# Attention scores of two neighbouring head groups, issued in turns from opposite row halves

**Profiler page.** How to read it: one execution, slowest core, us unless ns; L and a number is a source line. 1 busy time by engine, 2 the same in 40 slices (tenths; PEclk the granted TensorE clock), 3 DMA queues, 4 the chain that set the end, 5 groups by cost and what they waited for, 6 DMA issues and landing times. The chain is left out here.

```text
span 2206.9 us, 32856 instructions
## 1 busy us (share of the span) xinstructions
PE 2128.5 (96%) x13074; PEld 1835.4 (83%) x13074; DVE 1442.9 (65%) x2148; ACT 891.7 (40%) x1396; POOL 178.1 (8%) x251
## 2 busy tenths in 40 slices
PE   5999999999999999999999999999999999999998
PEld 3777767888888887788886998998888998898997
DVE  3487585664567766237967676875696775566764
ACT  3222374432342222235326555444455444444443
POOL 3422000010010000004310001000100000000000
PEclk9999999999999999999999999999999999999999
DMA  8544301333326666234420564776633666543663
GB/s 286 162 142 128 112 6 58 89 93 105 123 86 182 187 207 221 92 115 131 132 86 21 162 190 151 238 222 204 179 115 89 190 194 199 153 133 111 194 202 124
DMA packets 428653, 320.81 MB, mean 145 GB/s; under 512 B 25925, under 2 KB 379702, under 8 KB 428502
## 3 DMA queue, kind: packets, MB, share of 16 engines
q1 hardware_dynamic: 425408, 310.52, 46.6%
q0 software_dynamic: 2656, 8.03, 1.3%
q10 hardware_dynamic: 438, 0.17, 0.0%
HBM read 317.62 MB, written 1.05 MB: 144 GB/s over the span
## 5 line engine op out<-in xcount | busy, mean ns | idle before, releaser
L344 DVE TENSOR_TENSOR split<-raw,split 128x1024 fp32r<-128x1024 f32 (+1 forms) x382 | 459.6, 1208 | 368.1 <-ACT split L341 367.1
L355 PE MATMUL PS<-HH,split 128*128 128x256 f32 (+1 forms) x1752 | 585.0, 334 | 4.0 <-DVE HL L2212 1.7
L357 PE MATMUL PS<-HH,split 128*128 128x256 f32 (+1 forms) x1752 | 573.7, 327 | 0.0
L356 PE MATMUL PS<-HL,split 128*128 128x256 f32 (+1 forms) x1752 | 573.5, 327 | 0.0
L341 ACT ACTIVATE split<-raw 128x1024 fp32r<-128x1024 f32 (+1 forms) x382 | 389.5, 1034 | 363.0 <-PE PS L357 325.6
L355 PEld LDWEIGHTS PS<-HH,split 128*128 128x128 f32 x1752 | 329.1, 188 | 42.5 <-issue 10.2
L356 PEld LDWEIGHTS PS<-HL,split 128*128 128x128 f32 x1752 | 329.3, 188 | 31.2 <-issue 1.0
L357 PEld LDWEIGHTS PS<-HH,split 128*128 128x128 f32 x1752 | 329.0, 188 | 31.3
L355 PE MATMUL PS<-HH,apart 128*128 128x256 f32 x800 | 228.7, 286 | 16.9 <-DVE HL L495 11.7
L356 PE MATMUL PS<-HL,apart 128*128 128x256 f32 x800 | 224.8, 281 | 0.0
L357 PE MATMUL PS<-HH,apart 128*128 128x256 f32 x800 | 224.6, 281 | 0.0
(11 more groups left out here) (340 smaller groups left out, 3076.6 us busy)
## 6 DMA issues: line engine op xcount, KB each, us to landing
raw<-in_w_in_dram SPq DMA_DIRECT2D x120, 512.0 KB, 4.2
raw<-in_w_ffn_in_dram SPq DMA_DIRECT2D x88, 512.0 KB, 4.8
raw<-in_l_w_gate_up_dram SPq DMA_DIRECT2D x88, 512.0 KB, 3.9
G<-in_w_mod_dram SPq DMA_DIRECT2D x82, 512.0 KB, 4.0
raw<-in_w_ffn_out_dram SPq DMA_DIRECT2D x44, 512.0 KB, 3.5
raw<-in_l_w_down_dram SPq DMA_DIRECT2D x44, 512.0 KB, 4.6
raw<-in_l_w_in_dram SPq DMA_DIRECT2D x28, 512.0 KB, 3.9
raw<-in_w_attn_out_dram SPq DMA_DIRECT2D x16, 512.0 KB, 4.0
```

The source lines that it names most:

```text
L344: eng.tensor_tensor(c["low"], c["raw"], c["high"].bitcast(F32), ALU.subtract).then_inc(low_done, 1)
L355: pe.matmul(out, a[0], b[0], start=first, stop=False)
L356: pe.matmul(out, a[0], b[1], start=False, stop=False)
L357: return pe.matmul(out, a[1], b[0], start=False, stop=last)
```

**Old kernel.**

- Time, median of 3: 2223.32 us (2216.64 to 2223.63)
- Span of the profiled execution: 2206.9 us
- TensorE matmul / weight load busy: 96% / 83%
- VectorE / ScalarE busy: 65% / 40%
- Granted TensorE clock, mean: 0.991
- First layer's attention, 1641 to 1694 us: 53 us: TensorE 49.50, VectorE 36.83, ScalarE 32.27 us
- Second layer's attention, 1968 to 2002 us: 34 us: TensorE 31.56, VectorE 22.06, ScalarE 20.46 us

**Task.**

```python
def dsa_mixer(proj, pos):          # layer 0: 12 heads, 4 key heads
    q, k, v, qi, ki, wi, qm = _split(proj, A_SIZES)
    ...
    s = jnp.einsum('bqkgd,bqskd->bqkgs', qg, k_sel, ...) * scale
    p = jax.nn.softmax(jnp.where(valid, s, NEG), axis=-1)
    o = jnp.einsum('bqkgs,bqskd->bqkgd', p, v_sel.astype(jnp.float32))
    ...
def dilated_mixer(proj, pos):      # layer 1: 4 heads, three dilation patterns, merged by their sums
    ...
def memory_attention(qm, mem, g_mem, w_mem_kv):   # both layers: 4 heads on 256 memory tokens
    ...
    s = jnp.einsum('bshd,bmhd->bhsm', q, kv[:, :, 0], ...) * (HEAD_DIM ** -0.5)
    p = jax.nn.softmax(s, axis=-1)
    o = jnp.einsum('bhsm,bmhd->bshd', p, kv[:, :, 1].astype(jnp.float32))
...
def hybrid_layer(x, mem, pos, layer_idx, ...):
    ...
    x = x + jnp.concatenate([mix, mo], axis=-1) @ w_out
    x = x + swiglu_ffn(rms_norm_2(x, norm_ffn), w_gate_up, w_down)
    return x
```

**Change tried.**

`score(i)` becomes `score_two(i)`, called in even turns. It opens the banks of groups i and i+1 first, and then issues their matmuls alternately, one of each half. The scores of group i are issued in turn i or i-1 and no longer in turn i-2; the transposes move from one to two turns behind the turn number, the value products from two to three. ScalarE's copies to ET and VectorE's division follow by a turn. The buffers of SM and ET stay as they are.

```diff
-            def score(i):
+            def score_two(i):
+
                 if i == 0:
                     wait_queries(True)
                 elif i == own_first:
                     wait_queries(False)
-                for m, one in enumerate(gs[i][3]):
-                    ps = T.open((L + "s", i, m), s_banks)
-                    for c, q, k, w in one:
-                        ins = pe.matmul(ps[:, c:c + w], q, k, start=True, stop=True)
-                    T.close(ins, (L + "s", i, m))
+                left = []
+                for x in (i, i + 1):
+                    mine = []
+                    for m, one in enumerate(gs[x][3]):
+                        ps = T.open((L + "s", x, m), s_banks)
+                        mine += [(ps, c, q, k, w, (L + "s", x, m) if n == len(one) - 1 else None) for n, (c, q, k, w) in enumerate(one)]
+                    left.append(mine)
+                for n in range(max(len(mine) for mine in left)):
+                    for mine in left:
+                        if n < len(mine):
+                            ps, c, q, k, w, done = mine[n]
+                            ins = pe.matmul(ps[:, c:c + w], q, k, start=True, stop=True)
+                            if done:
+                                T.close(ins, done)
...
-            score(0)
-            score(1)
-            for i in range(len(gs) + 2):
-                if i + 2 < len(gs):
-                    score(i + 2)
-                if 1 <= i <= len(gs):
-                    g = gs[i - 1]
-                    pe.wait_ge(S(L + "exps"), sum(len(x[1]) for x in gs[:i]))
+            for i in range(len(gs) + 3):
+                if i % 2 == 0 and i < len(gs):
+                    score_two(i)
+                if 2 <= i <= len(gs) + 1:
+                    g = gs[i - 2]
+                    pe.wait_ge(S(L + "exps"), sum(len(x[1]) for x in gs[:i - 1]))
...
-                if i >= 2:
-                    g = gs[i - 2]
+                if i >= 3:
+                    g = gs[i - 3]
...
 # ScalarE
-            for i in range(len(gs) + 1):
+            for i in range(len(gs) + 2):
                 if i < len(gs):
...
-                if i >= 1:
-                    bs = blocks_of(gs[i - 1])
-                    if i >= 3:
-                        wait_result(act, (L + "o", i - 3))
+                if i >= 2:
+                    bs = blocks_of(gs[i - 2])
+                    if i >= 4:
+                        wait_result(act, (L + "o", i - 4))
...
 # VectorE
-            for i in range(len(gs) + 3):
+            for i in range(len(gs) + 4):
...
-                if i >= 3:
-                    take_o(i - 3)
+                if i >= 4:
+                    take_o(i - 4)
```

More of the change, by code:

```diff
@@ L2505, in _ @@
                         if b % 4 == 0:
-                            ps = T.open((L + "pt", i - 1, b // 4), PT_BANKS)
+                            ps = T.open((L + "pt", i - 2, b // 4), PT_BANKS)
                         c = n * g[2] + kb * P
-                        ins = pe.transpose(ps[:, b % 4 * P:(b % 4 + 1) * P], SM[:, (i - 1) % 3, c:c + P], ident[:, :])
+                        ins = pe.transpose(ps[:, b % 4 * P:(b % 4 + 1) * P], SM[:, (i - 2) % 3, c:c + P], ident[:, :])
                         if b == len(bs) - 1 or b % 4 == 3:
-                            T.close(ins, (L + "pt", i - 1, b // 4))
+                            T.close(ins, (L + "pt", i - 2, b // 4))
                 if e == 0 and i < MEM_STEPS:
                     next_memory(i)
-                if i - 2 in (0, own_first):
-                    wait_values(i == 2)
-                if i >= 2:
-                    g = gs[i - 2]
+                if i - 3 in (0, own_first):
+                    wait_values(i == 3)
+                if i >= 3:
+                    g = gs[i - 3]
                     bs = blocks_of(g)
                     for b in range(0, len(bs), 4):
-                        wait_read(pe, (L + "pt", i - 2, b // 4))
-                    ps = T.open((L + "o", i - 2), O_BANKS)
+                        wait_read(pe, (L + "pt", i - 3, b // 4))
+                    ps = T.open((L + "o", i - 3), O_BANKS)
                     for b, (n, kb) in enumerate(bs):
-                        ins = pe.matmul(ps[:, n * V_SLOT:n * V_SLOT + HEAD_DIM + 1], ET[:, (i - 2) % 2, b * P:(b + 1) * P], g[5][n][kb],
+                        ins = pe.matmul(ps[:, n * V_SLOT:n * V_SLOT + HEAD_DIM + 1], ET[:, (i - 3) % 2, b * P:(b + 1) * P], g[5][n][kb],
                                         start=(kb == 0), stop=(kb == g[2] // P - 1))
-                    T.close(ins, (L + "o", i - 2))
+                    T.close(ins, (L + "o", i - 3))
             for g in range(OUT_TILES[e] // 4):
@@ L2613, in _ @@
                                        bias=mz[:, i % 4, n:n + 1], scale=-1.0).then_inc(S(L + "exps"), 1)
-                if i >= 1:
-                    bs = blocks_of(gs[i - 1])
-                    if i >= 3:
-                        wait_result(act, (L + "o", i - 3))
+                if i >= 2:
+                    bs = blocks_of(gs[i - 2])
+                    if i >= 4:
+                        wait_result(act, (L + "o", i - 4))
                     for b in range(0, len(bs), 4):
-                        key = (L + "pt", i - 1, b // 4)
+                        key = (L + "pt", i - 2, b // 4)
                         w = P * min(4, len(bs) - b)
                         wait_result(act, key)
-                        read_out(act.activation(ET[:, (i - 1) % 2, b * P:b * P + w], bank(key)[:, 0:w], ACT.Copy), key)
+                        read_out(act.activation(ET[:, i % 2, b * P:b * P + w], bank(key)[:, 0:w], ACT.Copy), key)
                 if e == 0 and i < MEM_STEPS:
```

**Forecast.** The prediction took TensorE to bound both attention stages; 11 us of scores removed and 10 to 12 us of waits added cancel, giving 2224 us, no measurable change, range 2217 to 2232 us.

**Effect.** Run time went up by 0.67%.

The changed kernel took 2229.26 us in the median of six executions (2225.72 to 2236.41), the kernel before 2216.7 us in six, the three known ones among them: a ratio of 1.0067, 95% interval 1.0045 to 1.0090 (the two medians alone give 1.0057). It is slower, by about 12.5 us. The forecast was no measurable change, 2224 us, with a range up to 2232 us; it started from 2223.32 us for the kernel before, the median of three, which came out 6.6 us lower in the six.

What follows compares the result with a forecast made beforehand.

Steps and rivals of the forecast that it cites:

- likeliest case: Whole kernel: no measurable change, 2224 us, gain and loss cancelling; chance of staying within 0.3% was 0.60.
- A pair of groups from opposite halves costs what one group costs: Scores of both attention stages: near 6.3 us saved in the first layer, near 5 in the second, together 11 us.
- The shorter run-ahead brings waits: Both attention stages: scores no longer two groups ahead, so TensorE waits 0.4 to 0.9 us per pair, about 2 at starts.
- The waits sum to 10 to 12 us and cancel the gain: Both attention stages: added TensorE waits total 10 to 12 us against 11 us of score time removed.
- the price of a wait: Both attention stages: each new TensorE wait counted by its length only, from 0.4 to about 2 us.
- The way to slower: Both stages' starts and ends: waits each a microsecond or two longer outweigh the overlap, about 2233 us; chance of slower 0.24.

**Why the prediction was wrong in its likeliest case.**

The kernel became slower by 12.5 us (2229.26 against 2216.7 us, a ratio of 1.0067), where no measurable change was forecast. That the time lies within the stated 2217 to 2232 us is luck: the range allowed some 9 us above the 2223.32 us known for the kernel before, and that kernel then measured 6.6 us lower.

The main cause is TensorE's clock. The change shortens the distance between a group's scores and what is made of them; TensorE then waits for VectorE and ScalarE up to 3.03 us at a time, its clock falls to 1.2 GHz behind some of those waits, and the work that follows runs at half speed until the clock is back. With the larger waits of both attention stages filled with matmuls that nobody reads, and nothing else altered, the kernel took 2217.48 us (1.0006 of the kernel before, 0.9990 to 1.0023), where the changed kernel beside it took 2226.69 us: 9.2 of 11.2 us came back, although the work that has to wait did so as long as before (the first two groups of transposes for the next layer's memory product started 3.68 us apart, and 3.69 without the filling).

Point by point:

- *A pair of groups from opposite halves costs what one group costs, which saves 11 us of TensorE time.* Right in mechanism and size: eight passes of a pair took 1.13 us, as four did alone, twelve of the second layer's last groups 1.57 us as six had (1.56), and at the full clock all scores took 14.56 us in place of 25.85, 11.3 less. The Trainium skill, page "TensorE: Matmul & The Clock Gate", section "Part 3: Packing small matmuls — row/col tiling", states that matmuls on different row groups run concurrently; the trace agrees, with those 1.13 us.
- *The shorter run-ahead brings waits: about 2 us at the second layer's second pair, about 2 at its first value products, 0.4 to 0.9 for each later pair, about 2 at the first layer's transposes for the memory product.* Right in place at the starts and in the second layer. Measured there were 2.19, 2.49 and 0.77 to 1.95 us. At the first layer's start the transposes for the next layer's memory product, and that product, waited 3.03, 1.21, 0.56 and 1.17 us, against 0.55 and 1.16 before, more than the 2 us counted. In the first layer's middle, where pieces of the memory product stand, the pairs brought almost no wait (0.32 us in all).
- *The waits sum to 10 to 12 us and cancel the gain.* Near, and somewhat small. In the profiled executions TensorE's idle time in the two stages rose from 5.72 to 18.25 us, by 12.5. With the waits filled, at full clock, the stages took 68.46 and 47.00 us against 66.91 and 43.08 before, 5.5 us more; with 11.3 us of scores saved, waits and fillers together are some 17 us.
- *The step that failed* is the price of a wait. Each was counted at its own length. The granted clock, which stood at 1.00 in both stages of the profiled execution before, was in no term of the sum. After the change it was 0.50 from 1645 to 1666 and from 1693 to 1706.5 us in the profiled execution. The eight passes that take 1.13 us took 2.08 there. TensorE's busy time in the two stages rose from 104.27 to 109.64 us, although the scores needed 11.3 us less: by this difference, work at half the clock cost an estimated 16.7 us. With 12.5 us of waits and 11.3 us saved, that makes the 17.9 us by which the stages grew.
- *The way to slower: the waits are each a microsecond or two longer, at about 2233 us.* Near in time, but not the mechanism: the waits alone, 12.5 us against 11.3 saved, would have left about a microsecond, or some three by the lines below.

How much is clock and how much waits? A straight line through executions measured side by side, time against mean granted clock, falls by 1.6 us for each 0.001 in the kernel before (19 executions), in the changed one (10) and in the one with filled waits (10); in 25 earlier executions of the kernel before it falls by 1.95. On the first three lines the times at a clock of 0.990 are 2214.2, 2217.4 and 2219.3 us. So at equal clock the change costs about 3 us, the waits less the scores saved, though few of the changed kernel's executions reach that clock; and the medians of the clock, 0.983 against 0.989, account for 0.006 x 1600, some 10 us. The filling lifted the median to 0.9915, above the kernel before; at equal clock its matmuls cost about 2 us more. The changed kernel shows it within itself: two of its executions, with the same waits of 3.03 and 1.1 us, had about 34 and 10 us at half clock in the first layer's stage, and the stage took 79.94 and 70.87 us. In the two stages together TensorE was idle for 18.25 and 18.46 us, and busy for 109.64 and 101.41.

The Trainium skill, the same page ("TensorE: Matmul & The Clock Gate"), section "Part 1: The HAM clock gate (the "warmup" mystery)", states that TensorE's clock is gated to half when it has been idle and released by activity; the trace agrees at the first fall, to 0.50 behind an idle wait of 3.03 us, and at both returns to 1.00 behind busy stretches; before the second fall TensorE was idle for no more than 1.12 us at a time.

That the alternating issue is itself slow was refuted: with it, and the old lags and run-ahead, the kernel took 2216.50 us, 1.0004 of the kernel before (0.9988 to 1.0021). It gained nothing either: a pair needs its banks together, and in the second layer three pairs waited 2.19, 1.50 and 2.27 us for score banks, at a mean clock of 0.90 in that stage. Not settled is why one wait is followed by a fall and the same wait in another execution is not: that of 1.11 us at the end of the first layer was in one and not in the other. Nor is it shown where the kernel before loses clock in its slower executions (means down to 0.987), since only one execution of it, at 0.991, has a profile.

**What to carry to other kernels.**

A wait on TensorE, where it bounds a stage, is to be priced with the work behind it at half the clock, and not only at its length: here 12.5 us of new waits came with some 17 us of slower work. Look for a reordering's longest new wait and for several close together, and count the dense work that follows. Pairing work to save TensorE time also takes slack away, in banks and in run-ahead; check what filled the gaps that the paired work leaves. Where one execution is read, take the mean clock of many beside it, since the same program can differ by 9 us in one stage.

**What was not expected of the hardware.**

The opposite halves need no alternating issue: in the kernel before, two groups issued one behind the other, four passes each, took 1.14 us for all eight, and issued in turns 1.13. Nor did their passes start in the order of the program. Matmuls under way at the start of those two groups, and of a later one alone (stretch, length, matmuls, weight loads, granted clock, DMA):

```profile
1968.40:1968.50 0.10, 0.04 (x2) 0.04 (x2) 1.00 1.19 307
...
1973.10:1973.20 0.10, 0.06 (x1) 0.06 (x1) 1.00 0.00 0
```

A second pass is under way within 0.04 us, where the group alone has one pass for its first 0.26 us, although all four passes of the first group stand before those of the second in the program.

Filling the waits with useless matmuls made the changed kernel faster by 9.2 us. Two partial fillings took 2224.86 and 2225.78 us: in the first the trace shows the clock falling at other places, in the second the profiled execution shows no fall in either stage and the other nine had lower mean clocks. With the first of the two, the second layer's stage took 55.98 us at a mean clock of 0.79 with nothing altered there, against 47.95 us at 0.96.
